# Expert steps of a mixture-of-experts stage ordered in pairs on TensorE

### What does this kernel compute?

```python
def expert(acc, p):
    e_g, e_u, e_d, g = p
    a = jax.nn.silu(t @ e_g) * (t @ e_u)
    return acc + g[:, None] * (a @ e_d).astype(F32), None

routed, _ = lax.scan(expert, jnp.zeros(t.shape, F32), (wg, wu, wd, gates.T))
```

### Which lines change?

The loop over the steps goes by pairs on TensorE, ScalarE and VectorE. For a pair (n, n+1) TensorE does both gate-ups, then the downs of n-2 and n-1, then for each of the two the turn of the rows two steps ahead and the turn of its activations. The last two downs come after the loop. The turned activations no longer share bank 4 of PSUM; those of step n go to columns 256 to 383 of the gate-up bank 2 + n % 2, and the gate-up of n waits until the copy of step n-2 out of that bank is done. Loads, gathers and scatters on SyncE and GpSimd keep their order and their waits.

```diff
--- before.py
+++ after.py
@@ -1242,6 +1242,8 @@
 
             def gate_up(n):
                 W(x_copied, n + 1)
+                if n >= 2:
+                    W(actT_ready, n - 1)
                 pe.wait_ge(*raw_at_step(layer, n))
                 w = raw[n % NRAW][:, :, :].rearrange("p j (k q s) -> p k s j q", k=KD, s=2)
                 for k in range(KD):
@@ -1266,20 +1268,25 @@
 
             def turn_act(n):
                 W(act_ready, n + 1)
-                turn(ps[:, 4, 0:P], act[:, n % 2, :], P).then_inc(act_turned.sem, 1)
+                turn(ps[:, 2 + n % 2, 256:256 + P], act[:, n % 2, :], P).then_inc(act_turned.sem, 1)
 
             turn_x(0)
-            for n in range(NSTEP):
-                gate_up(n)
-                if n == 0:
+            for first in range(0, NSTEP, 2):
+                pair = (first, first + 1)
+                gate_up(first)
+                if first == 0:
                     turn_x(1)
-                if n >= 1:
-                    down(n - 1)
-                if n + 2 < NSTEP:
-                    turn_x(n + 2)
-                turn_act(n)
-                if n == PREP_STEP and layer + 1 < DEPTH:
-                    turn_params(layer + 1)
+                gate_up(first + 1)
+                for n in pair:
+                    if n >= 2:
+                        down(n - 2)
+                for n in pair:
+                    if n + 2 < NSTEP:
+                        turn_x(n + 2)
+                    turn_act(n)
+                    if n == PREP_STEP and layer + 1 < DEPTH:
+                        turn_params(layer + 1)
+            down(NSTEP - 2)
             down(NSTEP - 1)
             W(down_made, NSTEP)
             pe.sem_inc(narrow_free, 2)
@@ -1498,18 +1505,20 @@
                 act_(shared_s[:, c, :], ps[:, bank, NP_:T], ACT.Copy).then_inc(sh_copied.sem, 1)
             copy_x(0)
             W(spare_ready)
-            for n in range(NSTEP):
-                W(gu_made, n + 1)
-                act_(silu[:, n % 2, :], ps[:, 2 + n % 2, 0:128], ACT.Silu).then_inc(silu_ready.sem, 1)
-                if n == 0:
-                    copy_x(1)
-                if n + 2 < NSTEP:
-                    copy_x(n + 2)
-                if layer + 1 < DEPTH and n == PREP_STEP + 2:
-                    prepare_exp(layer + 1)
-                elif layer + 1 < DEPTH and n == PREP_STEP + 4:
-                    prepare_more(layer + 1)
-                    prepare_sin(layer + 1)
+            for first in range(0, NSTEP, 2):
+                for n in (first, first + 1):
+                    W(gu_made, n + 1)
+                    act_(silu[:, n % 2, :], ps[:, 2 + n % 2, 0:128], ACT.Silu).then_inc(silu_ready.sem, 1)
+                    if n == 0:
+                        copy_x(1)
+                for n in (first, first + 1):
+                    if n + 2 < NSTEP:
+                        copy_x(n + 2)
+                    if layer + 1 < DEPTH and n == PREP_STEP + 2:
+                        prepare_exp(layer + 1)
+                    elif layer + 1 < DEPTH and n == PREP_STEP + 4:
+                        prepare_more(layer + 1)
+                        prepare_sin(layer + 1)
             if layer + 1 < DEPTH:
                 for q in range(ADA_FIRST):
                     ada_copy(layer + 1, q, q % 2)
@@ -1879,7 +1888,7 @@
 
             def copy_actT(n):
                 W(act_turned, n + 1)
-                cp(actT[:, n % 2, :], ps[:, 4, 0:P]).then_inc(actT_ready.sem, 1)
+                cp(actT[:, n % 2, :], ps[:, 2 + n % 2, 256:256 + P]).then_inc(actT_ready.sem, 1)
 
 
             W(scores_turned)
@@ -1992,24 +2001,30 @@
                 else:
                     chain(ins)
 
-            for n in range(NSTEP):
-                activate(n)
-                if n >= 1:
-                    copy_y(n - 1)
-                copy_actT(n)
-                if n == 0:
-                    W(sh_copied, KD)
-                    tt(xT[:, :, 0:NP_], xT[:, :, 0:NP_], shared_p, ALU.add).then_inc(sh_added.sem, 1)
-                    chain(tt(shared_s, shared_s, modT[:, 40:48, 1:NC], ALU.mult))
-                    tt(xT[:, :, NP_:T], xT[:, :, NP_:T], shared_s, ALU.add)
-                if 1 <= n <= 3:
-                    gates(n - 1)
-                if layer + 1 < DEPTH and n == PREP_STEP + 1:
-                    prepare_rows(layer + 1)
-                elif layer + 1 < DEPTH and n == PREP_STEP + 3:
-                    prepare_angle(layer + 1)
-                elif layer + 1 < DEPTH and n == PREP_STEP + 6:
-                    prepare_bc(layer + 1)
+            for first in range(0, NSTEP, 2):
+                pair = (first, first + 1)
+                for n in pair:
+                    activate(n)
+                for n in pair:
+                    if n >= 2:
+                        copy_y(n - 2)
+                for n in pair:
+                    copy_actT(n)
+                for n in pair:
+                    if n == 0:
+                        W(sh_copied, KD)
+                        tt(xT[:, :, 0:NP_], xT[:, :, 0:NP_], shared_p, ALU.add).then_inc(sh_added.sem, 1)
+                        chain(tt(shared_s, shared_s, modT[:, 40:48, 1:NC], ALU.mult))
+                        tt(xT[:, :, NP_:T], xT[:, :, NP_:T], shared_s, ALU.add)
+                    if 1 <= n <= 3:
+                        gates(n - 1)
+                    if layer + 1 < DEPTH and n == PREP_STEP + 1:
+                        prepare_rows(layer + 1)
+                    elif layer + 1 < DEPTH and n == PREP_STEP + 3:
+                        prepare_angle(layer + 1)
+                    elif layer + 1 < DEPTH and n == PREP_STEP + 6:
+                        prepare_bc(layer + 1)
+            copy_y(NSTEP - 2)
             copy_y(NSTEP - 1)
 
             W(sgate_moved, 32)
```

### What did one profiled run look like?

How to read it: one execution, slowest core, us unless ns; L and a number is a source line. 1 busy time by engine, 2 the same in 40 slices (tenths; PEclk the granted TensorE clock), 3 DMA queues, 4 the chain that set the end, 5 groups by cost and what they waited for, 6 DMA issues and landing times.

```text
span 2019.0 us, 27950 instructions
## 1 busy us (share of the span) xinstructions
PE 1752.9 (87%) x11135; PEld 984.5 (49%) x11135; DVE 677.4 (34%) x1688; ACT 334.6 (17%) x743; POOL 687.3 (34%) x754
## 2 busy tenths in 40 slices
PE   3887678889999999999679766888899999999973
PEld 2652356545555555555357233654455555555532
DVE  1453673612222322222344458452122222222216
ACT  1221212111111211111012031211111111111101
POOL 1114010445455445545110501034445544554420
PEclk9987779899999999999879787989999999999996
DMA  8554437699899999999954453659999999999943
GB/s 257 188 174 145 149 120 272 250 405 372 306 410 400 379 370 370 387 361 347 354 172 152 160 167 106 232 221 416 393 365 374 365 374 366 363 372 364 369 168 154
DMA packets 216638, 588.86 MB, mean 292 GB/s; under 512 B 67705, under 2 KB 147277, under 8 KB 162622
## 3 DMA queue, kind: packets, MB, share of 16 engines
q1 hardware_dynamic: 143744, 506.10, 66.1%
q0 software_dynamic: 67232, 79.73, 11.7%
q10 hardware_dynamic: 5534, 1.26, 0.3%
HBM read 775.20 MB, written 56.95 MB: 412 GB/s over the span
## 4 chain that ended last, share of the span: by engine, by line
PE 68%; DVE 10%; DMA 10%; issue 7%; POOL 2%; ACTq 1%; ACT 1%; SPq 0%; POOLq 0%; DVEq 0%
PE ps L1249 34%; PE ps L1262 15%; PE ps L867 7%; DMA xg<-hrows,idx_x 3%; PE ps L963 3%; PE ps L1140 2%; DMA wide<-in_w_ada 2%; DMA ypart<-yrows_k 2%; PE ps L1201 1%; PE ps L910 1%; ACTq L532 1%; DMA vbuf<-in_cache_v 1%; PE ps L896 1%; DMA prevrow<-in_state_pool 1%; DVE vbuf L1844 1%
## 5 line engine op out<-in xcount | busy, mean ns | idle before, releaser
L1249 PE MATMUL ps<-raw,xTs 128*64 128x256 f32 x6144 | 745.8, 394 | 1.7 <-ACT xTs L1481 1.4
L1249 PEld LDWEIGHTS ps<-raw,xTs 128*64 128x64 f32 x6144 | 416.0, 136 | 273.1 <-issue 39.3
L816 POOL DMA_INDIRECT yrows_k<-ytok,idx_y x192 | 196.1, 1022 | 515.4 <-DVE ytok L1878 472.0
L1262 PE MATMUL ps<-dn,scratch 128*64 128x512 f32 x1536 | 361.4, 591 | 2.2 <-DVE scratch L1882 1.5
L1872 DVE TENSOR_TENSOR scratch<-scratch,ps 128x128 f32<-128x128 f32 x192 | 55.2, 288 | 716.4 <-ACT scratch L1503 716.3
L809 POOL DMA_INDIRECT xg<-hrows,idx_x x192 | 197.8, 1030 | 123.5 <-DVE idx_x L1966 65.2
L1878 DVE COPY ytok<-ps 128x512 f32<-128x512 f32 x192 | 132.7, 691 | 214.6 <-PE ps L1262 214.6
L1481 ACT ACTIVATE xTs<-ps 128x512 f32<-128x512 f32 x192 | 114.5, 597 | 426.3 <-PE ps L867 426.3
L1262 PEld LDWEIGHTS ps<-dn,scratch 128*64 128x64 f32 x1536 | 106.9, 135 | 147.3 <-issue 112.3
L867 PEld LDWEIGHTS ps<-cst,xg 128*128 128x128 f32 x768 | 82.5, 143 | 183.7 <-issue 146.1
L1503 ACT ACTIVATE scratch<-ps 128x128 f32<-128x128 f32 x192 | 53.3, 278 | 642.0 <-PE ps L1249 642.0
(11 more groups left out here) (364 smaller groups left out, 1402.2 us busy)
## 6 DMA issues: line engine op xcount, KB each, us to landing
raw<-in_exp_w_gate SPq DMA_DIRECT2D x128, 1024.0 KB, 8.1
raw<-in_exp_w_up SPq DMA_DIRECT2D x128, 1024.0 KB, 10.5
dn<-in_exp_w_down SPq DMA_DIRECT2D x128, 1024.0 KB, 9.2
wide<-in_w_ada SPq DMA_DIRECT2D x32, 1024.0 KB, 7.7
raw<-in_w_ada SPq DMA_DIRECT2D x16, 1024.0 KB, 13.3
wide<-in_w_in SPq DMA_DIRECT2D x16, 1024.0 KB, 8.3
ypart<-yrows_k SPq DMA_DIRECT2D x16, 1024.0 KB, 11.9
kbuf<-in_cache_k POOLq DMA_DIRECT2D x32, 256.0 KB, 3.0
```

Of the source, the lines that this page charges most:

```text
L816: pool.indirect_dma_start(yrows_k.rearrange("t (h d) -> (t h) d", h=2), bass.IndirectOffsetOnAxis(ap=idx_y[:, b:b + 1], axis=0), ytok[n % ...
L1249: ins = mm(ps[64 * h:64 * h + 64, 2 + n % 2, 0:256], xTs[n % 2][:, k % 4, 64 * (k // 4):64 * (k // 4) + 64], w[:, k, h], start=k == 0, sto ...
L1262: ins = mm(ps[64 * h:64 * h + 64, 5 + n % 2, :], actT[:, n % 2, 64 * j:64 * j + 64], dn[n % NDOWN][:, j, 512 * h:512 * h + 512], start=j = ...
```

### How fast was the old version?

| | |
|---|---|
| time, median of 3 runs | 2021.39 us (2021.39 to 2025.2) |
| profiled execution | 2021.04 us, span 2019.0 us |
| granted TensorE clock, mean | 0.924 of full speed |
| busy share: PE, PE weight load, DVE, ACT, POOL | 87%, 49%, 34%, 17%, 34% |
| gate-up matmuls (L1249) | 6144, busy 745.8 us |
| down matmuls (L1262) | 1536, busy 361.4 us |
| turns of rows (L867 from xg) | 768, busy 128.2 us; idle before them 31.2 us, for the gathered rows |
| chain that ended last, by engine | PE 68%, DVE 10%, DMA 10%, issue 7% |

### Did it help?

New time over old: 1.0474, so slower.

The kernel with steps in pairs takes 2121.98 us (median; 2113.34 to 2128.98) against 2023.3 us before: a ratio of 1.0474, 95% interval 1.0417 to 1.053. It is slower by 4.7%, far over the upper end of the range, 2045 us. The profiled execution took 2113.34 us, its span is 2111.6 us, 92.6 us more than before (2019.0).

A forecast was written before the change was run, and what follows sets the result against it. The prediction took TensorE to set the pace in the steady expert stage, with no wait for data. A 32 us gain less 25 us for late gathers left about 7 us, giving 2014 us, range 1988 to 2045.

The forecast's parts named there:

- The path: GpSimd's queue: later downs delay scatters and the gathers behind them; lead 15.6 us falls to 8 to 11, or 5.7.
- the price of the late gathers: Steady steps and layer starts: late gathers give back 25 us, some 20 plus 5.
- a gain of 32: Steady expert stage on TensorE: about 0.20 us a step less over some 160 steps, 32 us.
- some 20 us with the waits in between: Steady steps: a gather about 1 us late once in six steps, 27 times, some 20 us.
- 5 us for the starts of the layers: Each layer's start, gathers queued behind spare weights really moved: shorter leads cost an estimated 5 us more.
- The landing of 6.8 us: GpSimd's DMAs: a scatter takes 6.8 us to land, and a gather was assumed to be like it.
- changes of kind: TensorE's three switches a step among gate-up, down and turns: 0.54 us a step, halved by pairs, 0.27 us less.
- 0.14 was told: Next pair's first gate-up follows its own activation copy by one turn group: an estimated 0.14 us a pair given back.
- 0.18 us for each: TensorE's filling and draining at each of three changes of kind: about 0.18 us, 0.54 us a step.
- The strongest way to a slower time: Layer starts: gathers land up to 21 us after issue; each used spare pair stalls TensorE about 8 us, making 2045 us.

### Why was the prediction wrong?

The prediction was 2014 us with a range of 1988 to 2045, faster at 0.50. The kernel took 2121.98 us, 4.7% more than before.

**The main cause.** TensorE waits for gathered token rows: 94.5 us of the profiled execution, 31.2 before. The gathers share GpSimd's in-order queue with the scatters of results and the spare weight loads. In pairs a down runs up to a step later, so its scatter does, and the gather behind it. The lead, from a gather's issue to the moment TensorE could turn its rows, was 15.2 us in the median and is 9.7 us now; at its shortest (median 5.2 us, every sixth step) it is less than the 6.9 us in which the gathers of those steps landed, and 26 of the 28 such steps after the first twelve steps of each layer waited, mostly 1 to 2 us. With the scatters, and the spare down loads behind them, put two steps later in that queue, and the pairs kept, the wait fell to 16.1 us and the kernel took 2015.6 us, 0.9955 of before (0.9936 to 0.9973). With the pairs taken away and only the gathers issued later, behind the step's scatter and spare loads, it took 2099.35 us, 74 us more than the kernel before in the same comparison (2024.95).

**What was right.** The path was named: which gather is late, that it is the one behind the spare loads, once in six steps, and its lead (5.7 us told, 5.2 measured).

**The step that failed: the price of the late gathers.** The prediction set 25 us against a gain of 32: gathers late by about 1 us 27 times, "some 20 us with the waits in between", and 5 us for the starts of the layers. After the first twelve steps of a layer the waits grew from 1.5 to 56.8 us, 37 of them. The landing of 6.8 us, taken from the scatters of the kernel before, was close for the gathers that came late (6.9 us in the median); the lead was shorter, 5.2 us and not 5.7. So the usual shortfall was 1.7 us, not 1.1, and 27 times 1.1 us would already have been 30 us, not 20. By kind: 24 turns of every sixth step waited 38.4 us, two more waited 6.3 and 7.1 us for gathers that took 11.5 and 12.7 us to land (why is not known), and 11 turns of other steps waited 5.0 us, which the prediction did not count. The waits in the first twelve steps grew by 8 us (17.7 to 26.1, without the wait for each layer's first gather, 12 us in all in both kernels), near the 5 that were told. The first gather of a layer lands 4.0 us after its issue; where spare weights that are really moved stood ahead of it in the same queue, three gathers of the kernel before took 21, 22 and 29 us (that queue moved 4.1 MB in the 30 us around the first of them, 0.8 MB in 30 us of the steady stage). The Trainium skill, "DMA: Bandwidth & Descriptors", section "Issuing engines are not separate DMA queues", states that DMAs of all issuing engines run on the same 16 DMA engines and interleave; the trace is in line with it, with 4.0 us at the stage's head against about 7 us amid the weight loads.

**The term that was missing: the clock.** TensorE's granted clock was 1.00 in the steady stage before. With waits in every few pairs it falls to 0.50 in short stretches, 97 us in all against 25. All of it came with or right after waits: 48 us with five waits of 6.3 to 12.5 us, 41 us in twelve places where TensorE had waited 1.5 to 2.6 us, and 8 us at the first gathers of the layers, as before the change. Half of the 72 us more, 36 us, is at most what this costs, since part of it passes in waiting. The Trainium skill, "TensorE: Matmul & The Clock Gate", section "HAM oscillation — how this bites in real kernels", tells that waits for DMA between groups of matmuls throw the array back to half clock, and prices it at half of the throttled time. The trace agrees: with the lead restored the half clock lasted 22 us.

**The gain was mis-sized too.** An undisturbed pair takes 12.19 us where two steps took 12.37: 0.09 us a step, not 0.20, so about 18 us in all, not 32. The timeline divides it: gate-ups 7.31 us for two instead of 2 x 3.68, downs 3.54 instead of 2 x 1.81, turns 1.34 instead of 2 x 0.70. So the changes of kind that were saved brought 0.05 us at the gate-ups, 0.08 at the downs and 0.06 at the turns, where a wait of 0.10 us more for the activation copy (0.14 was told) is already taken off. The prediction had 0.18 us for each, "from the spacing of the matmuls", and the trace before does not give that: its gate-up matmuls start in pairs 0.227 us apart, so 16 pairs take 3.63 of the 3.68 us and leave 0.05; four pairs of downs at 0.428 us leave 0.10 of 1.81.

**And the ends of the stages were not looked at.** From the last down of layer 1 to the first gate-up of layer 2 there were 362.3 us before and 371.3 after. The loads of the results went out 8.0 us after the last down instead of 4.5, and the first of them was usable 10.7 us later instead of 7.3. Ahead of them in SyncE's queue stand the loads of the next layer's modulation weights: the last of these was issued 5.3 us before the last down ended, and is now issued 3.7 us behind it, so they share the DMA engines with the results. The pairs bring this with them: with the scatters moved the stretch was 374.8 us, with the down loads moved 371.4, and with late gathers and no pairs 362.3. That the modulation loads make the whole difference is argued, not shown.

**The sum,** in the profiled executions: 63 us of waits for rows, 7.5 us of one wait for expert weights, which before had none (with the scatters moved it was 10.8 us in two waits), up to 36 us of half clock, 12 us at the stages' ends (9.0, 1.6 before the end and 1.7 ahead of the first stage), less 18 us of gain: 101 us, of which some counts twice, as half clock passes in waits; 92.6 us were measured.

**The other side was there, but underpriced.** The strongest way to a slower time was given as late gathers at each layer's start, 2045 us. It was the right resource in the wrong stretch: the steady steps lost 55 us more than before, the starts 8. A rival cause, that the pairs send the weight loads out in bunches of 6 MB and gathers land late behind them, is not the main one: with the down loads put one place later, and bunches of 2 and 4 MB, the wait was 114.9 us and the time 2134.59 us in its one execution, while with the loads left as bunched as in the changed kernel and the scatters moved the wait was 16.1 us. What the bunches add to a landing was not separated: in the median a scatter took 6.8 us before and 7.9 after.

### What carries over to other kernels?

When an engine's work is reordered, follow what its results release into queues that the diff leaves alone: an in-order queue that mixes "store the result of n" with "fetch for n + 4" turns a later result into a later fetch. Compare the new lead of each fetch with its landing time under load, step by step and not on average, and count a shortfall at more than its length, since a TensorE that waits every few steps also loses its clock. Putting the stores two steps later in that queue took back here what the reordering had cost, 106 us (2121.98 less 2015.6). On the kernel before, without the pairs, it was not tried.

### What did the runs show of the hardware?

- An indirect gather or load for which every index is out of bounds still held GpSimd's queue for 1.0 us, and with the gap behind it 1.3 us: the three of a spare block put 3.9 us between the scatter that the queue had waited for and the gather that came late.
- A gather of up to 128 rows of 2 KB landed in 4.0 us at the head of a stage, in 7.7 us in the median while the DMA engines moved 344 GB/s (1500 to 1900 us, after), and in 21 to 29 us behind spare weights that were really moved in the same queue (before).
- TensorE stood at half clock for 97 us in 1301 us of expert stages: 48 us with five waits of 6.3 to 12.5 us, 41 us after waits of only 1.5 to 2.6 us in twelve places, 8 us at the heads of the stages. With waits in few places it was 25 us (before) and 22 us (scatters moved).
